# A bidirectional encoder layer on 8 cores: the first projection's order, the chain's first loads, the attention's last steps, and the chain's last norm

## The edit

Four parts. (1) The projection loads x's first tile ahead of the second weight tile, splits the work on the second tile behind the first tile of x, moves four loads of small tensors into the loop, and lets PE wait for each weight tile by itself. (2) The chain's ring buffers are allocated ahead of the attention, in a room that the attention's tables share, and the attention's SP queue fills them: turned v of 4 slots and `left` of 3 slots. (3) At the attention's end PE's order is changed, the half copies 2 to 5 go from ACT to DVE, and the block copies of two of three groups go to GpSimd. (4) The chain's last norm: ACT adds the epsilon (Identity), and GpSimd raises the result to the power -0.5; before, ACT took logarithm and exponential.

```diff
@@ projection, SP @@
                 load(0)
-                load(1)
                 for k in range(KT):
+                    if k == 1:
+                        load(1)
...
@@ projection, PE @@
-                for p in range(2):
-                    pe.wait_ge(cut_low, p + 1)
                 for k in range(KT):
                     pe.wait_ge(x_low, k + 1)
                     for i in range(EARLY):
+                        if k == 0 and i == first_of[PIECES[i][0]]:
+                            pe.wait_ge(cut_low, PIECES[i][0] + 1)
...
@@ projection, ACT @@
                 cut(0)
-                cut(1)
                 for k in range(KT):
                     act.wait_ge(x_in[k], 16)
                     nc.scalar.activation(xh[:, k, :], x[k % len(x)], ACT.Copy, scale=par("ln1_g", k)).then_inc(x_high, 1)
+                    if k == 0:
+                        cut(1)
+                    if k == 3:
+                        act.dma_start(g.small[:, :], g.d["small"]).then_inc(consts_in, 16)
...
@@ projection, DVE @@
-                for p in range(2):
-                    fold_in(p)
-                for p in range(2):
-                    cut(p)
+                fold_in(0)
+                cut(0)
                 for k in range(KT):
                     dve.wait_ge(x_high, k + 1)
+                    if k == 0:
+                        low_x(0)
+                        fold_in(1)
+                        cut(1)
...
@@ attention, SP @@
                 sp.wait_ge(consts_in, 64)
+                sp.wait_ge(scaled, NI)
+                for n in range(X_RING):
+                    load_turned_v(sp, g, n)
+                sp.wait_ge(solving, 2 * (BLK - 1) * 2)
+                sp.wait_ge(late_solving, 2 * (BLK - 1))
+                for n in range(LEFT_RING):
+                    load_left(sp, g, n)
...
@@ attention, PE @@
+                for u in range(NU):
+                    score(u)
+                    if u:
                         turn(u - 1)
                     if u >= 2:
                         times_v(u - 2)
-                    if u == NU:
-                        join(0)
-                        join(1)
-                        halve(2)
-                        halve(3)
+                times_v(NU - 2)
+                for x in range(2):
+                    pe.wait_ge(maxed[x], NU)
+                halve(0)
+                halve(1)
+                turn(NU - 1)
+                join(0)
+                join(1)
+                halve(2)
+                halve(3)
+                times_v(NU - 1)
                 for b in range(2):
...
                     if b == 0:
                         join(2)
                         join(3)
-                halve(4)
-                halve(5)
+                        halve(4)
+                        halve(5)
                 join(4)
                 join(5)
@@ attention, ACT @@
-                keep_half(2)
-                keep_half(3)
...
-                keep_half(4)
-                keep_half(5)
@@ attention, DVE @@
-                for j in range(4):
-                    keep_whole(j)
...
+                for j in range(2, 6):
+                    keep_whole(j - 2)
+                    late_half(j)
+                keep_whole(4)
+                keep_whole(5)
                 dve.wait_ge(col_rooted, 1)
...
@@ chain, SP @@
-                for n in range(SLOTS):
-                    if n == 1:
-                        load_residual(sp, g)
+                load_residual(sp, g)
+                for n in range(LEFT_RING, SLOTS):
...
@@ chain, ACT @@
                     act.wait_ge(var_done, f + 1)
-                    nc.scalar.activation(rstd[:, f, :], tail_ps[f][:, 0:OWN], ACT.Ln, bias=eps[:, 0:1]).then_inc(logged, 1)
-                for f in range(FT):
-                    act.wait_ge(logged, f + 1)
-                    nc.scalar.activation(rstd[:, f, :], rstd[:, f, :], ACT.Exp, scale=-0.5).then_inc(rooted, 1)
+                    nc.scalar.activation(rstd[:, f, :], tail_ps[f][:, 0:OWN], ACT.Identity, bias=eps[:, 0:1]).then_inc(floored, 1)
@@ chain, GpSimd, behind its last slot @@
+                pool.wait_ge(blank, 3)
+                for f in range(FT):
+                    pool.wait_ge(floored, f + 1)
+                    nc.gpsimd.tensor_tensor(rstd[:, f, :], rstd[:, f, :], power[:, :], ALU.pow).then_inc(rooted, 1)
```

More of the change, by code:

```diff
@@ L371, in _ @@
                     nc.scalar.activation(xh[:, k, :], x[k % len(x)], ACT.Copy, scale=par("ln1_g", k)).then_inc(x_high, 1)
+                    if k == 0:
+                        cut(1)
+                    if k == 3:
+                        act.dma_start(g.small[:, :], g.d["small"]).then_inc(consts_in, 16)
+                        act.dma_start(g.dirsel[:, :], g.d["dirsel"]).then_inc(consts_in, 16)
+                        act.dma_start(bias, g.d["bias6"]).then_inc(bias_in, 16)
+                        act.dma_start(dirs, g.d["dirind6"]).then_inc(bias_in, 16)
                     for b in range(3):
@@ L551, in _, with low_x @@
                 chained(nc.vector.tensor_scalar(fold[:, 1, :, :].rearrange("p m k -> p (m k)"), mixes, 0.5, None, ALU.mult))
-                for p in range(2):
-                    fold_in(p)
-                for p in range(2):
-                    cut(p)
+                def low_x(k):
+                    nc.vector.scalar_tensor_tensor(out=xl[:, k, :], in0=x[k % len(x)], scalar=par("ln1_g", k), in1=xh[:, k, :].bitcast(F32),
+                                                   op0=ALU.mult, op1=ALU.subtract).then_inc(x_low, 1)
+                fold_in(0)
+                cut(0)
                 for k in range(KT):
                     dve.wait_ge(x_high, k + 1)
+                    if k == 0:
+                        low_x(0)
+                        fold_in(1)
+                        cut(1)
                     for b in range(3):
@@ L565, in _ @@
                             tt(rstd[:, cols], rstd[:, cols], sq[b][:, :], ALU.add).then_inc(totalled, 1)
-                    nc.vector.scalar_tensor_tensor(out=xl[:, k, :], in0=x[k % len(x)], scalar=par("ln1_g", k), in1=xh[:, k, :].bitcast(F32),
-                                                   op0=ALU.mult, op1=ALU.subtract).then_inc(x_low, 1)
+                    if k:
+                        low_x(k)
                 dve.wait_ge(consts_in, 64)
@@ L594, in _, with load_turned_v, load_left @@
                 finish(NP - 1)
+LEFT_RING, X_RING = 3, 4
+def load_turned_v(eng, g, n):
+    for h in range(2):
+        eng.dma_start(g.x_ring[n % X_RING][HALVES[1 - h], h, :, :], g.v_turn_dram[n, HALVES[1 - h]].rearrange("p (f t) -> p f t", f=FT)
+                      ).then_inc(g.turned_v_in[n % X_RING], 16)
+def load_left(eng, g, n):
+    eng.dma_start(g.left_ring[n % LEFT_RING][:, :, :, :, :].rearrange("p k h f t -> p (k h f t)"), g.left_dram[n]).then_inc(g.left_in[n % LEFT_RING], 16)
 def attention(nc, g):
@@ L614, in attention @@
     with Ctx(nc, "att") as c:
-        cos, sin = c.sb("cos", (P, KEYS)), c.sb("sin", (P, KEYS))
+        cos, sin = c.sb("cos", (P, KEYS)), g.early_room[:, 0:KEYS]
         later_keys, query_raw = c.sb("key", (P, HEADS - len(g.first_keys), KEYS)), c.sb("query", (P, HEADS, OWN))
@@ L618, in attention @@
         values = c.sb("values", (KT_TOK, KTILES, RW))
-        diag, inv = c.sb("diag", (P, GROUPS, BLK, BLK)), c.sb("inv", (P, GROUPS, BLK, BLK))
+        diag = g.early_room[:, X_RING * 2 * FT * HD:].rearrange("p (a i j) -> p a i j", a=GROUPS, i=BLK)
+        inv = c.sb("inv", (P, GROUPS, BLK, BLK))
         tmp = c.sb("tmp", (P, GROUPS, (BLK // 2) ** 2))
@@ L623, in attention @@
         diag_made, inv_blank, solving, late_solving = (c.sem(n) for n in ("diag_made", "inv_blank", "solving", "late_solving"))
-        two = lambda name: [c.sb(f"{name}{s}", (P, THIRD)) for s in range(2)]
-        sq, with_sin = (two(n) for n in ("sq", "with_sin"))
+        sq, with_sin = ([c.sb(f"sq{s}", (P, THIRD)) for s in range(2)],
+                        [g.early_room[:, KEYS + s * THIRD:KEYS + (s + 1) * THIRD] for s in range(2)])
         cos_room = c.sb("with_cos", (P, COS_RING * THIRD))
@@ L749, in times_v @@
                     h, t = UNITS[u]
-                    pe.wait_ge(turn_copied, min(2 * u + 3, 2 * NU))
+                    pe.wait_ge(turn_copied, 2 * u + 3 if u < NU - 2 else 2 * u + 2)
                     if u == 0:
@@ L769, in join @@
                 def join(j):
-                    if j // 2 < 2:
-                        pe.wait_ge(kept, j // 2 + 1)
+                    if j < 2:
+                        pe.wait_ge(kept, 1)
                     else:
-                        pe.wait_ge(late_kept, 1)
+                        pe.wait_ge(late_kept, j // 2)
                     pe.wait_ge(half_copied, j + 1)
@@ L783, in _ @@
                 pe.wait_ge(scaled, NI)
-                for u in range(NU + 2):
-                    if u < NU:
-                        score(u)
-                    if u == NU:
```

(68 more changed lines are left out.)

## What the kernel has to compute

```python
def encoder_layer(x, p, lambda_init):
    n = rms_norm(x, p['ln1_g'])
    proj = n @ p['w_in']                       # RWKV r,k,v and attention q,k,v
    ...
    ya = rwkv7_mixer(n, r, k, v, p)            # recurrence over chunks, both directions
    yb = diff_attention(qd, kd, vd, p, lambda_init)
    x = x + jnp.concatenate([ya, yb], axis=-1) @ p['w_out']
    n2 = rms_norm(x, p['ln2_g'])
    return x + (jax.nn.silu(n2 @ p['w_gate']) * (n2 @ p['w_up'])) @ p['w_down']

# at the end of rwkv7_mixer: the chain's last norm
    mu = jnp.mean(y_sum, axis=-1, keepdims=True)
    var = jnp.mean(jnp.square(y_sum - mu), axis=-1, keepdims=True)
    yn = (y_sum - mu) * lax.rsqrt(var + GN_EPS)
    yn = yn * p['lnx_g'].reshape(H, N) + p['lnx_b'].reshape(H, N)
    out = (yn + bonus).reshape(B, T, RWKV_WIDTH) * g
```

## Baseline

| what | before |
|---|---|
| time, median of 2 runs (945.48 to 945.62) | 945.55 us |
| the profiled execution | 942.52 us |
| its span on the slowest core (core 4) | 940.7 us |
| spans of the 8 cores | 925.9 to 940.7 us |
| busy PE, DVE, ACT, POOL | 83%, 51%, 32%, 29% |
| ACT cast and DVE subtraction of one weight tile (means) | 1.05 and 1.29 us |
| last instruction of the attention ends | 633.4 us |
| first product of the feed-forward stage | 750.1 us |

### One profiled run, no edit

One profiled execution on the slowest core, in us unless ns is written; L12 is line 12 of the kernel. 1 busy time (PEld: TensorE's weight loads), 2 busy tenths in 40 slices (PEclk: granted clock), 3 DMA queues, 4 the chain that ended last, 5 costly groups with the idle time before them and its releaser, 6 DMA issues. The chain is left out here.

```text
span 940.7 us, 15114 instructions; the slowest of 8 cores (925.9 to 940.7 us)
## 1 busy us (share of the span) xinstructions
PE 776.2 (83%) x5882; PEld 691.3 (73%) x5882; DVE 483.4 (51%) x909; ACT 299.1 (32%) x633; POOL 274.6 (29%) x420
## 2 busy tenths in 40 slices
PE   3879999999996995157469376885888999999998
PEld 3879999999995344157335254774667899999998
DVE  6856968769411438686558997723333421111000
ACT  6330112110211776387671233632334430000000
POOL 0001323334000544762057888202333001001000
PEclk9879999999998985566579565755557988888989
DMA  6311234242411403244251000007566075556661
GB/s 216 113 68 45 82 109 141 73 131 91 145 46 43 136 1 88 77 179 179 112 169 50 1 0 1 2 2 203 183 214 245 4 258 194 198 201 192 175 197 50
DMA packets 42931, 108.53 MB, mean 115 GB/s; under 512 B 5316, under 2 KB 20244, under 8 KB 42616
## 3 DMA queue, kind: packets, MB, share of 16 engines
q1 hardware_dynamic: 34148, 99.61, 32.7%
q10 hardware_dynamic: 8712, 7.95, 2.6%
HBM read 85.68 MB, written 21.86 MB: 114 GB/s over the span
## 5 line engine op out<-in xcount | busy, mean ns | idle before, releaser
L161 PE MATMUL proj_bank_ps<-proj_x_parts,proj_wl 128*128 128x352 f32 x480 | 159.0, 331 | 21.8 <-DVE proj_x_parts L566 16.4
L162 PE MATMUL proj_bank_ps<-proj_x_parts,proj_wh 128*128 128x352 f32 x480 | 158.0, 329 | 0.0
L163 PE MATMUL proj_bank_ps<-proj_x_parts,proj_wh 128*128 128x352 f32 x480 | 157.6, 328 | 0.0
L1783 PE MATMUL ffn_bank_ps<-ffn_n,late_w 128*128 128x174 f32 x704 | 119.3, 339 | 0.0
L1783 PEld LDWEIGHTS ffn_bank_ps<-ffn_n,late_w 128*128 128x128 f32 x704 | 119.1, 212 | 0.0
L161 PEld LDWEIGHTS proj_bank_ps<-proj_x_parts,proj_wl 128*128 128x128 f32 x480 | 93.2, 194 | 22.9 <-issue 16.4
L162 PEld LDWEIGHTS proj_bank_ps<-proj_x_parts,proj_wh 128*128 128x128 f32 x480 | 93.0, 194 | 0.0
L163 PEld LDWEIGHTS proj_bank_ps<-proj_x_parts,proj_wh 128*128 128x128 f32 x480 | 93.0, 194 | 0.0
L340 ACT CAST proj_wh<-proj_w 128x1024 fp32r<-128x1024 f32 x32 | 33.1, 1047 | 154.6 <-DVE proj_w L441 62.1
L425 POOL TENSOR_TENSOR proj_left<-proj_raw,proj_taps 128x348 f32<-128x348 f32 (+1 forms) x28 | 23.2, 828 | 182.0 <-DVE proj_raw L469 125.2
L1320 PE MATMUL slot_inner_ps<-slot_right,ops_a_kd 64*128 64x128 f32 x336 | 37.6, 392 | 38.8 <-POOL slot_right L1361 19.2
(11 more groups left out here) (314 smaller groups left out, 1487.4 us busy)
## 6 DMA issues: line engine op xcount, KB each, us to landing
proj_w<-in_w_in SPq DMA_DIRECT2D x24, 512.0 KB, 3.5
late_w<-in_w_gate SPq DMA_DIRECT2D x22, 512.0 KB, 3.3
late_w<-in_w_up SPq DMA_DIRECT2D x22, 512.0 KB, 3.3
left_scratch<-slot_left SPq DMA_DIRECT2D x21, 512.0 KB, 2.7
chain_left<-left_scratch SPq DMA_DIRECT2D x21, 512.0 KB, 4.5
late_w<-in_w_down SPq DMA_DIRECT2D x16, 512.0 KB, 4.5
late_w<-in_w_out SPq DMA_DIRECT2D x8, 512.0 KB, 5.4
prep_k<-in_x SPq DMA_DIRECT2D x6, 528.0 KB, 11.7
```

The costliest lines, as they stand in the source:

```text
L161: nc.tensor.matmul(out, ll, rh, start=start, stop=False)
L162: nc.tensor.matmul(out, lh, rl, start=False, stop=False)
L163: return nc.tensor.matmul(out, lh, rh, start=False, stop=stop)
L1783: last = mm(up_bank(b)[:, 0:OWN], w(i, k), n2[:, k, :], start=k == 0, stop=k == KT - 1)
```

## On the chip

Change in run time: +11.0%.

The changed kernel took 1046.87 us (median of 11 runs, 1043.72 to 1058.32) where the kernel before took 945.25 us (median of 10). These medians are over all executions; the ratio of the fast ones alone, without those in which a die ran clearly longer at a lower clock, is 1.1101 (95% interval 1.1041 to 1.1161). The kernel is slower by about 102 us, far beyond the range that was forecast.

What follows compares the result with a forecast made beforehand. PE's own rate was taken to set the time except at four joints where it waits. Start -2, attention's end -2, chain's start -7.6 and last norm +4.2 summed to -7.4 us: 938 us, 8 times in 10 between 929 and 946.

Steps and rivals of the forecast that it cites:

- a power at four multiplications: Chain's last norm: each GpSimd power guessed at 2.2 us, four in series, fourth ending at about 749.9 us; +4.2 us.
- The prediction's rival: Chain's last norm: a power costs 5.5 us or more, fourth ends 17.4 us later, time 951 us; no separate chance.
- If it costs about what a multiplication does, the norm gains 2 us.: Chain's last norm: a GpSimd power priced about like a multiplication gains 2 us, for a time near 932 us.
- Start, -2 us: Projection's start: first product about 3 us sooner, then PE waits about 1 us for the second weight tile; -2 us.
- Attention's end, -2 us: Attention's end: last half copy earlier on DVE, one product of the values fills an idle PE stretch; estimated -2 us.
- Chain's start, -7.6 us: Chain's start and slot 1: two PE waits on loads vanish, issued during the attention; -4.3 and about -3.3 us.

## Review

### Why the prediction was wrong

The main cause is the price of the power. GpSimd needs 28.2 us for one tensor of 128x174 raised to a tensor of -0.5, four of them stand one behind the other between the chain's variance and the feed-forward stage, and the other engines soon run out of work meanwhile. The stretch from the chain's end (the last slot's first step) to the first product of the feed-forward stage grew from 19.1 to 125.8 us. On a second chip, on which the kernel before took 923.52 us, the changed kernel with logarithm and exponential back on ACT took 917.68 us, and with a multiplication in the power's place 916.88 us; with the power alone put into the kernel before, the median span of cores 4 to 7 grew by 106 to 108 us.

- **The step that failed: a power at four multiplications, 2.2 us, a term of +4.2 us.** The prediction called it a guess, since no row had the price. The power measured 28.2 us, 51 multiplications of 0.55 us, and the term +106.7 us. The place was right at this price (four in series, all on the path), the size was off by a factor of 13 in one power; a range of 17 us was far too narrow for a term whose price nobody had seen.
- **The prediction's rival, a power at ten multiplications or more, 5.5 us, and a time of 951 us**, had the right direction and mechanism, but its price was again a multiple that no row gave, five times too small, and a slowdown of over 2% got a chance of 3%.
- **"If it costs about what a multiplication does, the norm gains 2 us."** Wrong. With a multiplication in the power's place the stretch from the chain's end to the feed-forward stage was 19.0 us, as with the ACT form. PE's last six groups of output products of the attention's half start beside the norm, take 7.3 us either way and end behind it: 2.8 us behind ACT's last result (735.96 against 733.21 us), 5.0 us behind GpSimd's (738.46 against 733.42). The feed-forward stage begins 1.59 us behind their end in both. So the 5 us of ACT, two table loads among them, were not on the path, and the change had nothing to win there; the prediction counted from the norm's end and left these products out.
- **Start, -2 us: the first product 3 us sooner, less 1 us of waiting for the second weight tile.** The first product did come 3 to 4 us sooner (medians 12.6 against 16.2 us on the first chip, 12.6 against 15.9 on the second), but little of it reached the end of the projection: the last product started 1.4 us sooner on the first chip and 0.8 us later on the second, where the cores of one run differ by 3 to 4 us. On core 4 of the second chip PE waited 0.5 us for the second weight tile, and then 2.3 us for the second tile of x behind that weight tile's work. The prediction counted the first wait and left out the second.
- **Attention's end, -2 us, from the last half copies on DVE and a product moved into an idle stretch.** From the first to the last product on the score banks it measured -2.3 us in the medians on the second chip (159.0 against 161.3). The last copies did start earlier, on core 4 of the first chip at 620.92 instead of 627.10 us. PE's order, the half copies and the block copies changed together, so which of them gave how much is not shown.
- **Chain's start, -7.6 us, from two waits for loads that are now issued during the attention.** On core 4 of the first chip PE began 0.07 us behind GpSimd instead of 4.29 (-4.2), and slot 1 came 3.4 us sooner: 7.7 us. In the medians of the cores on the second chip it is 6.0 us: 2.9 in the chain, and 3.1 from the attention's last score product to the chain; there DVE now writes the column norm, 0.94 us, behind its last copies, which takes back part of the first wait. Right in kind, a fifth too high.

Without the norm the forecast's terms made -11.6 us. With the norm on ACT the medians of the stretches add up to -7.5 us, as the start gave nothing clear of the spread of the cores and the chain's start less than forecast; the slowest core, over all executions, gained 5.8 us, and why it gained less than the medians is not shown.

The Trainium skill's "GPSIMD Engine Reference", § 3.1 "Elementwise — side-by-side cycle accounting", has about 2.6 cycles per element for an add of two tensors, which at the 1.2 GHz of its § 1 "Specifications" makes an estimate of 174 x 2.6 / 1.2 = 0.38 us. The trace's multiplication took 0.55 us, of that order; the power, at 162 ns per column, is some 75 times above the 2.2 ns per column of that estimate. Here the price of one operation on GpSimd, 0.55 us, said nothing of another's, 28.2 us on the same shape.

### What to carry to other kernels

An operation that no row of the profile has is not to be costed by a multiple of a cheap one on the same engine; measure it once by itself, at two widths, before it goes on the path, and give it a wide range until then. Before work is taken from an engine to shorten a joint, look at what else ends at that joint: here PE's own products ended last, and the norm that was moved ended no later than they did. A head start for the first product is worth only what the waits behind it leave; follow the stage to its last product before counting it.

### What the runs showed of the hardware that was not expected

**A power on GpSimd is paid by the column.** With the four powers cut to different shapes, 128x174 took 28.44 us, 128x87 14.20 and 128x16 2.89: 162 ns per column and about 0.3 us for the instruction. 64 partitions of 174 columns cost as much as 128 (28.15 and 28.44 us), and the four powers of the changed kernel, on four different tensors, differ by about 1% (28.10 to 28.44 us on core 4). Other exponents, other values and other forms of the operation were not tried. The Trainium skill's "GPSIMD Engine Reference", § 2 "Architecture", has eight cores that each own 16 partitions; the two times of 64 and 128 partitions agree.

**The DVE's first instruction behind a power can be slow.** It is the multiplication by the norm's result, on core 4 of the kernel after (duration ns: least, median, most):

```profile
L1694 DVE TENSOR_TENSOR chain_y<-chain_y,chain_rstd x4: 341/576/682, 757.9 to 842.1; 128x174 f32<-128x174 f32 x4
```

and of the kernel before:

```profile
L1662 DVE TENSOR_TENSOR chain_y<-chain_y,chain_rstd x4: 331/335/341, 745.1 to 747.0; 128x174 f32<-128x174 f32 x4
```

Three of the four run while GpSimd computes the next power and take 0.53 to 0.68 us; the last, with GpSimd idle, takes 0.34, as all four did before. But the DVE is not slow as such beside a power. The timeline of the kernel after shows the addition right behind, of the same shape and also with two inputs:

```profile
757.91 0.53 DVE L1694 TENSOR_TENSOR chain_y<-chain_y,chain_rstd 128x174 f32<-128x174 f32 x1 [25.68 <-POOL chain_rstd L1617]
...
758.47 0.34 DVE L1695 TENSOR_TENSOR solved_mix<-chain_y,solved_bonus 128x174 f32<-128x174 f32 x1
```

It takes 0.34 us while the same power still runs, and with the powers of four shapes two of the three multiplications beside a power took 0.35 and 0.38 us, the third 0.69. So what slows some of them is not shown; here it lies in the shadow of the power and costs nothing. The Trainium skill's "GPSIMD Engine Reference", § 1 "Specifications", says that the two engines share an interface to the memory, with contention when a DVE instruction has two inputs there; the slow multiplications have two, and so has the addition that was not slowed, so the trace bears this out only in part.

**PE comes back slow after a long stop.** Windows of core 4 (us, busy us of PE, PEld, DVE, ACT and POOL, granted clock, DMA share, GB/s), of the kernel after, before and behind the feed-forward stage's start:

```profile
730.00:845.00 115.00, 6.59 (x45) 6.33 (x44) 5.37 (x16) 0.06 (x1) 112.05 (x4) 0.55 0.00 0
845.00:855.00 10.00, 10.00 (x48) 10.00 (x49) 2.94 (x10) 1.40 (x5) 0.00 (x0) 0.71 0.47 156
```

and of the kernel before, its first 10 us of that stage:

```profile
750.00:760.00 10.00, 9.91 (x66) 9.91 (x67) 4.06 (x15) 2.09 (x6) 0.00 (x0) 0.99 0.76 229
```

The stage's first products in the kernel before, in its timeline:

```profile
750.09 3.82 PE L1764 MATMUL ffn_bank_ps<-solved_mix,late_w 128*128 128x174 f32 x24 [1.64 <-DVE ffn_eps L1801]
```

After 108.4 us without a product PE starts on the lower of its two levels: the granted clock is 0.50, 1.2 GHz, from 845 to 849 us, and 1.00, 2.4 GHz, from 851 to 855. Over the first 10 us of the stage it is 0.71 instead of 0.99. The first 24 products take 6.62 us instead of 3.82, and the longest of the stage's 64 output products takes 657 ns instead of 415. On the second chip the stage took 173.1 us with the multiplication in the power's place, and 175.1 us in the same layout behind the powers of four shapes, a stop of some 70 us; behind the power alone, in the layout of before and with a stop of 108 us, it took 174.9 us. So the stop and not the new layout lengthens the stage, and such a wait cost about 2 us more than itself there. On the first chip the stage's medians grew by 3.6 us, but its cores were already 11 us apart before.
